# Top-k rounds in every second step and the softmax division behind the score mask, in a two-layer fp32 transformer block on TensorE

**Trace summary.** The page is one execution under the profiler, slowest core; times in us unless marked ns, Lnnn a source line. Parts: engine busy times, 40 slices in busy tenths (PEclk is TensorE's granted clock), DMA queues, the critical chain, the costliest instruction groups (busy, mean ns, idle before and its releaser), DMA issues. The chain is left out here.

```text
span 2248.1 us, 30308 instructions
## 1 busy us (share of the span) xinstructions
PE 2056.2 (91%) x11592; PEld 1749.9 (78%) x11592; DVE 1237.5 (55%) x2338; ACT 853.7 (38%) x1402; POOL 499.4 (22%) x339
## 2 busy tenths in 40 slices
PE   6998898999999999799989999998899989798994
PEld 6888777788888889787778888877887878677773
DVE  3665765445443455667555444459932233488885
ACT  4443444322221345343342122233234452267772
POOL 2654322000000246433100000015443334200001
PEclk9998999999999999899999999999999999799997
DMA  4111010432231111111042232116555432589995
GB/s 156 57 57 38 30 37 19 178 113 91 78 112 56 43 66 48 39 38 39 28 178 85 85 112 112 56 47 152 85 163 156 141 122 96 200 333 392 389 391 203
DMA packets 61627, 270.95 MB, mean 121 GB/s; under 512 B 15040, under 2 KB 19904, under 8 KB 37056
## 3 DMA queue, kind: packets, MB, share of 16 engines
q1 hardware_dynamic: 52864, 237.84, 30.7%
q10 hardware_dynamic: 6048, 22.02, 2.5%
q0 software_dynamic: 2592, 9.44, 1.1%
HBM read 244.14 MB, written 37.19 MB: 125 GB/s over the span
## 5 line engine op out<-in xcount | busy, mean ns | idle before, releaser
L1241 PE MATMUL fill_ps<-w_hi,h_hi 128*128 128x256 f32 (+1 forms) x704 | 213.7, 304 | 13.9 <-ACT values L866 5.2
L1241 PE MATMUL fill_ps<-w_hi,h_lo 128*128 128x256 f32 (+1 forms) x704 | 204.6, 291 | 0.0
L1241 PE MATMUL fill_ps<-w_lo,h_hi 128*128 128x256 f32 (+1 forms) x704 | 204.2, 290 | 0.0
L516 DVE TENSOR_TENSOR ffn_silu<-ffn_silu,ffn_up 128x512 f32<-128x512 f32 x44 | 30.2, 687 | 286.1 <-ACT ffn_silu L474 286.1
L795 POOL TENSOR_TENSOR w_lo<-w_raw,w_hi 128x1024 fp32r<-128x1024 f32 x60 | 152.3, 2550 | 158.7 <-ACT w_hi L858 158.7
L322 POOL TENSOR_SCALAR norm_ss<-norm_ss 128x1 f32<-128x1 f32 x24 | 4.8, 201 | 797.0 <-ACT ffn_raw_d L316 738.6
L1702 POOL TENSOR_TENSOR w_lo<-w_raw,w_hi 128x1024 fp32r<-128x1024 f32 x48 | 127.6, 2672 | 163.8 <-ACT w_hi L1787 163.8
L1241 PEld LDWEIGHTS fill_ps<-w_hi,h_hi 128*128 128x128 f32 x704 | 141.2, 201 | 27.0 <-issue 16.1
L528 DVE TENSOR_TENSOR x<-ffn_down,x 128x512 f32<-128x512 f32 x176 | 119.2, 689 | 71.2 <-PE ffn_down L590 70.4
L575 PE MATMUL ffn_up<-h_hi,w_hi 128*128 128x512 f32 x384 | 151.9, 396 | 3.5 <-PEq L772 3.5
L474 ACT ACTIVATE ffn_silu<-ffn_up 128x512 f32<-128x512 f32 x44 | 26.3, 598 | 336.7 <-PE ffn_up L575 336.6
(11 more groups left out here) (444 smaller groups left out, 5545.5 us busy)
## 6 DMA issues: line engine op xcount, KB each, us to landing
moe_raw_gu<-in_w_e_gu SPq DMA_DIRECT2D x46, 1024.0 KB, 12.2
w_raw<-in_w_mix SPq DMA_DIRECT2D x28, 1024.0 KB, 4.9
w_raw<-in_w_two SPq DMA_DIRECT2D x23, 1024.0 KB, 5.0
moe_raw_d<-in_w_e_down SPq DMA_DIRECT2D x23, 1024.0 KB, 8.8
w_raw<-in_w_gate SPq DMA_DIRECT2D x22, 1024.0 KB, 5.4
w_raw<-in_w_up SPq DMA_DIRECT2D x22, 1024.0 KB, 6.5
ffn_raw_d<-in_w_down SPq DMA_DIRECT2D x22, 1024.0 KB, 4.9
moe_in<-in_zero SPq DMA_DIRECT2D x23, 512.0 KB, 7.5
```

Source lines behind the costliest of these rows:

```text
L516: nc.vector.tensor_tensor(act_t[:, b, :], act_t[:, b, :], up_ps[1][b][:], ALU.mult).then_inc(prod_done, 1)
L1241: last = nc.tensor.matmul(b[:, 0:cols], aw[:, k, t * P:(t + 1) * P], ww[:, k, 0:cols], start=k == 0 and n == 0, stop=k == KD - 1 and n == 2)
```

**Starting point.**

- time before, median of 3: 2244.62 us (2243.65 to 2249.85)
- profiled execution: 2249.85 us, span 2248.1 us, mean granted clock 0.956
- PE busy: 2056.2 us, 91% of the span
- DVE busy: 1237.5 us, 55%
- ACT busy: 853.7 us, 38%
- POOL busy: 499.4 us, 22%
- step loops of the two mixers: about 104 to 375 us and 845 to 1115 us of the span
- attention loop of the third block: about 1682 to 1820 us

**Computes.**

```python
def fox_attention(q, k, v, cum_logf):
    logits = einsum('bhqd,bhkd->bhqk', qb, k) * scale + cb[..., :, None] - cum_logf[..., None, :]
    p = softmax(where(mask, logits, -inf));  return einsum('bhqk,bhkd->bqhd', p, v)

def diff_attention(q, k, v, lam):
    a = p[:, :, 0] - lam * p[:, :, 1];       return einsum('bhqk,bhkd->bqhd', a, v)

def dsa_attention(q, k, v, q_idx, k_idx, w_idx, topk):      # topk = 128
    score = einsum('bqh,bhqk->bqk', wib, relu(s_idx));  _, sel = lax.top_k(where(mask, score, -inf), topk)
    # gather the selected k, v and attend
```

**Change tried.** In both step loops `store` moves from ahead of `score_max` and `copy_pt` to behind them, in the same step. In the mixer loop a top-k round takes 2 steps in place of 4: `find` in every even step and `take` in every odd one, for steps 0 to 25, in place of steps 0, 1, 4, 5, ... 48, 49; the three instructions that turn the marks into a mask move from step 52 to step 27. No instruction is added or removed.

```diff
@@ mixer, VectorE @@
                 for n in range(LAST + 1):
-                    if n >= 7 and n % TB == 3 and n < STEPS + 4:
-                        store((n - 7) // TB)
                     if n < STEPS:
                         score_max(n)
                     if 2 <= n < STEPS + 2 and (n - 2) % TB < 2:
                         copy_pt(n - 2)
+                    if n >= 7 and n % TB == 3 and n < STEPS + 4:
+                        store((n - 7) // TB)
                     if n in TURN_AT:
...
                     for part in range(3):
                         if n - 2 - part in SQUARE_AT:
                             normalise(SQUARE_AT[n - 2 - part], part)
-                    r = TOP_EARLY + n // TB
-                    if r < TOPK // 8 and n % TB < 2:
-                        (take if n % TB else find)(r)
-                    if n == TB * (TOPK // 8 - TOP_EARLY):
+                    r = TOP_EARLY + n // 2
+                    if r < TOPK // 8:
+                        (take if n % 2 else find)(r)
+                    if n == 2 * (TOPK // 8 - TOP_EARLY) + 1:
                         dve.wait_ge(taken, 3 * (TOPK // 8))
@@ third block, VectorE @@
                 for n in range(REL_LAST + 1):
-                    if n >= 7 and n % TB == 3 and n < REL_STEPS + 4:
-                        store((n - 7) // TB)
                     if n < REL_STEPS:
                         score_max(n)
                     if 2 <= n < REL_STEPS + 2 and (n - 2) % TB < 2:
                         copy_pt(n - 2)
+                    if n >= 7 and n % TB == 3 and n < REL_STEPS + 4:
+                        store((n - 7) // TB)
```

**Outcome.** The kernel now needs 1.7% more time.

| | before | after |
|---|---|---|
| median | 2244.14 us (4 runs) | 2282.56 us (4 runs) |
| profiled execution, span | 2249.85 us, 2248.1 us | 2284.88 us, 2283.2 us |
| PE busy | 2056.2 us | 2079.1 us |
| DVE busy | 1237.5 us | 1232.4 us |
| mean granted clock | 0.956 | 0.949 |

The changed kernel is slower by the ratio 1.0167, 95% interval 1.0148 to 1.0185, or 38.4 us between the medians. It has the same 30308 instructions, yet TensorE is busy 23 us longer.

The account below looks back on a forecast made before the run. TensorE was taken to bound the loops, with VectorE mattering where TensorE waits for it. The terms 9 + 9 + 3 - 7 gave +14 us, taken as 12 for possible overlap: 2257 us, between 2246 and 2268.

Parts of the forecast that it names:

- The division in the steps without filler: Steps 55, 67 and 79: the later division holds up the value matmul 1.5 us a step, 9 us in two layers.
- The added find and take in the early steps: Find of step 14, with later division, adds 2.8 us, take of step 19 1.9 us; two layers, about 9 us.
- The relief of steps 26 to 49: Rounds leave these steps, where VectorE is full and TensorE partly idle: 3.5 us a layer, 7 us given back.
- Steps with a short filler: These steps and the third block's last heads add some 3 us through the later division.
- The rival of the forecast: Relief in steps 37 to 50 saves some 8 us a layer, late divisions hide: about 2236 us; faster, chance 0.11.

**Why the prediction was wrong.**

The direction was right, the size was not: +12 us was forecast (2257 us), +38.4 us was measured (2282.56 us). The step that failed is the price of a wait: each new wait of TensorE was counted as its own idle time, and the slower matmuls behind it at nothing, though the forecast's own rival reckoned with a slow clock behind waits. Two more terms, 9 us for early waits and 7 us given back by relieved steps, nearly cancelled in the sum. With the faster top-k rounds alone, on which most of both rests, the kernel took 2242.17 against 2245.32 us, no difference that can be told: that these two errors did not show in the total is luck.

The main cause: the division of a finished head by its row sums frees the one accumulator bank that the next head's first value matmul writes. Placed behind the score mask and the copy, it ends 1.6 us after the score. Where TensorE has no filler between score and value (steps 55, 67 and 79), TensorE then waits 1.72 us, and with nearly every such wait its granted clock falls from 1.00 to 0.50 for 3 to 10 us. With the division late in these three steps alone the kernel took 23.6 us more (2268.92 against 2245.32 us); with output projection work moved into these three steps the changed kernel came down from 2282.56 to 2259.73 us. With the division late everywhere and the top-k rounds at their old pace it took 34.0 us more, so the other late divisions carry about 10 us.

- **The division in the steps without filler** was forecast at 1.5 us a step, 9 us in two layers. The wait was nearly right, 1.72 us, 10.3 us in all. What failed is the price put on it, its idle time alone. In steps 47 to 84 of the first layer the same 530 matmuls were busy 103.65 us in place of 93.57 us. So the stretch lost 15.0 us, of which 4.9 us is idle time and 10.1 us is slower work, at a granted clock of 0.88 in place of 0.96, and the second layer lost the same. By the Trainium skill ("TensorE: Matmul & The Clock Gate", Part 1: The HAM clock gate) the gate sets TensorE's rate from how busy the engine has lately been, and passes either half of the clock pulses or all of them; here the trace agrees: 1.00 and 0.50 are the only levels in it, and the drop in step 55 comes 0.2 us behind the end of the wait.
- **The added find and take in the early steps** were forecast at 9 us in two layers, and this step failed too. The find was read rightly: the first wait of a head in step 15 grew from 4.64 to 6.89 us, and its value matmul started 2.8 us later. The take stood in the chain to the rotated keys, as forecast: the normalisation ahead of it began 1.6 us later, and the score mask behind it 3.2 us later (at 189.55 in place of 186.35 us). But three operations of VectorE behind that mask were shorter and ended only 0.3 us later than before, and TensorE had the rotated keys only 0.8 us later (193.88 before, 194.66 after; the wait itself shrank from 5.78 to 3.36 us). Before, then after:

```profile
186.56 2.25 DVE L1051 TENSOR_TENSOR diff_qk<-diff_qk,par 128x256 f32<-128x256 f32 x1
188.85 0.58 DVE L1017 TENSOR_TENSOR rope_a<-diff_qk,const 128x128 f32<-128x128 f32 x1
189.46 1.31 DVE L1018 TENSOR_TENSOR rope_a<-diff_qk,const 128x128 f32<-128x128 f32 x1
```

```profile
189.76 0.64 DVE L1051 TENSOR_TENSOR diff_qk<-diff_qk,par 128x256 f32<-128x256 f32 x1
190.44 0.29 DVE L1017 TENSOR_TENSOR rope_a<-diff_qk,const 128x128 f32<-128x128 f32 x1
190.76 0.29 DVE L1018 TENSOR_TENSOR rope_a<-diff_qk,const 128x128 f32<-128x128 f32 x1
```

  The same three operations took 4.14 us before and 1.22 us after. Before, GpSimd was at work beside all three, as these rows show; after, its split of the weights (w_lo) ended at 190.12 us and it stood idle until 191.52 us. That GpSimd's work made them longer is read from these times; no run varied it alone.

```profile
185.19 3.34 POOL L795 TENSOR_TENSOR w_lo<-w_raw,w_hi 128x1024 fp32r<-128x1024 f32 x1
188.47 0.81 POOL L812 CAST unit_hi<-unit_in 128x512 fp32r<-128x512 f32 x1
189.36 1.26 POOL L814 TENSOR_TENSOR unit_lo<-unit_in,unit_hi 128x512 fp32r<-128x512 f32 x1
```

  With the new pace of the rounds alone the time was 2242.17 us, a ratio of 0.9992 (0.998 to 1.0004).
- **The relief of steps 26 to 49** was forecast to give back 7 us. It gave nothing that can be measured: with the new rounds alone steps 22 to 47 took 82.67 us, against 82.72 us before. Before, VectorE ran a take while GpSimd worked on the inverse root, which ended at 272.67 us, and began the normalisation of k at 272.82 us; the take was hidden. In step 46 of the changed kernel VectorE has time to spare instead, and idles for 1.40 us ahead of that normalisation, because its input comes from the same inverse root:

```profile
274.15 0.68 DVE L1171 TENSOR_TENSOR h_lo<-fill_ps,h_hi 128x512 fp32r<-128x512 f32 x1
276.23 3.10 DVE L1040 TENSOR_TENSOR dsa_qk<-dsa_qk,mix_root 128x768 f32<-128x768 f32 x1 [1.40 <-POOL mix_root L804]
279.37 0.69 DVE L1091 CUSTOM_DVE_ANT_0 s_ps<-s_ps,const 128x512 f32<-128x512 f32 x1
```

  The 3.1 us normalisation still stands ahead of the mask and the division of step 47, so the wait before that head's value matmul is 4.19 us, where it was 1.34 us; a wait of 1.26 us shortly ahead of it in the kernel before is gone.
- **Steps with a short filler**, with the last heads of the third block, were forecast at about 3 us for the kernel. This term was too small: all divisions but those of the three bare steps carry about 10 us (34.0 less 23.6 us). Five more heads of the first layer now wait, 0.46 to 1.01 us each, 3.4 us together, and the head of step 39 waits 0.45 us, where it waited 1.34 us before. Once the three bare steps are filled, 14.4 us are left in the kernel, and steps 22 to 47 hold 3.6 us of it in the first layer and 4.0 us in the second. The third block's loop lost nothing.
- **The rival of the forecast**, a time of 2236 us, rested on late divisions that hide behind queued matmuls and on a relief of 8 us a layer, which did not come. They hide only where a filler stands in that step: with six matmuls of 128x512 there, TensorE lost 0.1 to 0.2 us in place of 1.72 us.

How the six waits of 1.72 us share the clock cost among themselves stays open: with equal waits the clock stayed low for 3 to 10 us, and once, in the kernel with the late division alone, it did not fall within 8 us.

**What to carry to other kernels.**

An instruction of VectorE that frees the accumulator bank that TensorE writes next is on TensorE's path, even when VectorE is busy only half of the time, as here: put it ahead of work whose result is needed a step later, or put filler matmuls between the point where its input is ready and the matmul that wants the bank. Before pricing a new wait of a dense TensorE, read the granted clock behind the waits that the trace already has, and count the slower matmuls as well; here they cost 1.5 to 2 times the idle time (7.7 beside 5.1 us, 10.1 beside 4.9 us). And relieving an engine of work speeds up nothing where that work ran while the engine would have waited for another one.

**What the runs showed of the hardware.**

- With a wait of 1.72 us between dense matmuls, in a stretch that had stood at clock 1.00 for 20 us or more, the granted clock fell to 0.50, at the earliest 0.7 us before the wait ended and at the latest 1.4 us behind it; the matmuls that followed without a gap did not bring it back for 3 to 10 us. Seventeen of eighteen such waits, in three kernels, show it. Here 0.50 is the lower of TensorE's two levels, 1.2 GHz of 2.4 GHz.
- In the same steps of the kernel with the filler, gaps of 0.1 to 0.2 us left the clock at 1.00 throughout.
- Equal waits cost unequal amounts of clock: 1.7 to 5.1 us of full-rate time each, by the granted clock summed over the stretch behind them, and in one case nothing within 8 us.
- Three operations of VectorE on 256 and 128 columns took 2.25, 0.58 and 1.31 us while GpSimd was at work, and 0.64, 0.29 and 0.29 us where it was idle for most of their time.
